# Experts of a mixture layer: token parts stacked in one matmul operand, longer weight runs, earlier loads, the first overflow block as a further round

**Profiler page.** One profiled execution on the slowest core, in us unless ns is written; L12 is line 12 of the kernel. 1 busy time (PEld: TensorE's weight loads), 2 busy tenths in 40 slices (PEclk: granted clock), 3 DMA queues, 4 the chain that ended last, 5 costly groups with the idle time before them and its releaser, 6 DMA issues.

```text
span 2764.5 us, 29856 instructions
## 1 busy us (share of the span) xinstructions
PE 2540.2 (92%) x11718; PEld 1916.5 (69%) x11718; DVE 1610.3 (58%) x1875; ACT 1211.5 (44%) x1279; POOL 117.8 (4%) x180
## 2 busy tenths in 40 slices
PE   3998999998999999789999899899789999999857
PEld 2786788885877776558888688778556666666535
DVE  6777665544667556453223345443378888888643
ACT  1323322224455545342222334442267777777532
POOL 1001000000000000000000100000011100110010
PEclk7999999999999999899999999999889999999979
DMA  7554455532222221112232232122389999999631
GB/s 260 183 183 152 153 175 174 177 110 65 77 61 77 77 77 61 46 61 92 92 106 84 84 96 77 54 76 84 132 301 376 378 374 375 375 376 379 227 118 54
DMA packets 332278, 447.70 MB, mean 162 GB/s; under 512 B 13936, under 2 KB 222732, under 8 KB 332172
## 3 DMA queue, kind: packets, MB, share of 16 engines
q1 hardware_dynamic: 323084, 416.84, 44.5%
q0 software_dynamic: 5344, 18.09, 2.0%
q10 hardware_dynamic: 3744, 11.27, 1.1%
HBM read 429.40 MB, written 16.78 MB: 161 GB/s over the span
## 4 chain that ended last, share of the span: by engine, by line
PE 86%; DVE 6%; issue 3%; ACT 3%; DMA 1%; POOL 0%; SPq 0%; POOLq 0%; DVEq 0%; ACTq 0%
PE pj L1851 19%; PE pj L1853 18%; PE pj L1852 18%; PE M L2051 4%; PE M L2053 4%; PE M L2052 4%; PE M L1841 3%; PE pj L2051 2%; PE pj L2053 2%; PE pj L2052 2%; PE M L1950 1%; DVE acc L1193 1%; DMA raw<-in_ada_w_dram 1%; PE M L2040 1%; ACT L780 1%
## 5 line engine op out<-in xcount | busy, mean ns | idle before, releaser
L1851 PE MATMUL pj<-h_hi,w_hi 128*128 128x512 f32 x1600 | 644.9, 403 | 34.6 <-DVE h_lo L1244 15.1
L1201 DVE TENSOR_TENSOR w_lo<-raw,w_hi 128x1024 fp32r<-128x1024 f32 (+1 forms) x300 | 358.5, 1228 | 501.8 <-ACT w_hi L770 501.1
L1852 PE MATMUL pj<-h_lo,w_hi 128*128 128x512 f32 x1600 | 628.1, 393 | 0.0
L1853 PE MATMUL pj<-h_hi,w_lo 128*128 128x512 f32 x1600 | 628.1, 393 | 0.0
L1493 DVE TENSOR_TENSOR ew_lo<-eraw,ew_hi 128x2048 fp32r<-128x2048 f32 x198 | 451.2, 2295 | 102.2 <-ACT ew_hi L906 102.0
L906 ACT ACTIVATE ew_hi<-eraw 128x2048 fp32r<-128x2048 f32 x198 | 378.8, 1917 | 144.9 <-PE pj L2053 63.5
L770 ACT ACTIVATE w_hi<-raw 128x1024 fp32r<-128x1024 f32 (+1 forms) x300 | 298.2, 1036 | 203.4 <-PE pj L1853 142.2
L1851 PEld LDWEIGHTS pj<-h_hi,w_hi 128*128 128x128 f32 x1600 | 303.9, 190 | 108.2 <-issue 45.8
L1853 PEld LDWEIGHTS pj<-h_hi,w_lo 128*128 128x128 f32 x1600 | 303.3, 190 | 65.8
L1852 PEld LDWEIGHTS pj<-h_lo,w_hi 128*128 128x128 f32 x1600 | 304.1, 190 | 63.1 <-issue 2.2
L2051 PE MATMUL M<-ew_hi,xgT_hi 128*64 128x512 f32 x528 | 211.2, 400 | 11.3 <-DVE xgT_lo L1498 6.4
(11 more groups left out here) (432 smaller groups left out, 3005.9 us busy)
## 6 DMA issues: line engine op xcount, KB each, us to landing
eraw<-in_w_dram SPq DMA_DIRECT2D x198, 1024.0 KB, 8.5
raw<-in_ada_w_dram SPq DMA_DIRECT2D x48, 1024.0 KB, 5.2
raw<-in_f_w_in_dram SPq DMA_DIRECT2D x44, 1024.0 KB, 5.0
raw<-in_w_in_dram SPq DMA_DIRECT2D x20, 1024.0 KB, 5.1
raw<-in_f_w_out_dram SPq DMA_DIRECT2D x16, 1024.0 KB, 5.2
raw<-in_m_w_in_dram SPq DMA_DIRECT2D x16, 1024.0 KB, 5.3
raw<-in_a_w_in_dram SPq DMA_DIRECT2D x12, 1024.0 KB, 5.2
y_rows<-ytok ACTq DMA_DIRECT2D x33, 256.0 KB, 5.6
```

The source lines that it names most:

```text
L1201: V.send(TN(w_lo[:, q % 4, 0:z - b, :], raw[:, n % 3, b - s0:z - s0, :], w_hi[:, q % 4, 0:z - b, :].bitcast(F32), ALU.subtract), s("lo_rea ...
L1851: mm(o, wh, hi[:, k, :], start=k == 0, stop=False)
L1852: mm(o, wh, lo[:, k, :], start=False, stop=False)
L1853: ins = mm(o, wl, hi[:, k, :], start=False, stop=k == G["nk"] - 1)
```

**Starting point.**

- time, median of 3 runs: 2767.21 us (2766.16 to 2768.5)
- span of the profiled execution: 2764.5 us
- TensorE busy: 2540.2 us (92%)
- VectorE busy: 1610.3 us (58%)
- ScalarE busy: 1211.5 us (44%)
- HBM read / written: 429.40 MB / 16.78 MB
- expert weight loads: 198 of 1 MB, median 8.5 us from issue to landing
- ScalarE, high part of one unit (L906): 1917 ns, 198 times
- VectorE, low part of one unit (L1493): 2295 ns, 198 times
- TensorE, one matmul of w1 or w3 (L2051 to L2053), 64 columns of tokens, 512 of weights: 393 to 400 ns, 528 times each line
- TensorE, weight loads for them: 135 ns

**Reference program.**

```python
def swiglu_expert_block(xb, e):          # xb (rows, 1024) float32; 32 experts, D_EXPERT = 512
    return (jax.nn.silu(xb @ w1[e]) * (xb @ w3[e])) @ w2[e]

def hier_moe(h, w_grp, w_exp, w1, w3, w2):
    # T = 512 tokens: top-1 of 4 groups, then top-2 of its 8 experts; gate = softmax(top_l) * p_g
    ...
    A = T * TOP_K                        # 1024 assignments, sorted by expert id
    dest = pad_start[eid_s] + rank       # place of each assignment in its expert's block
    buf = jnp.zeros((P, D), xt.dtype).at[dest].set(xt[tok_s])
    ybuf = lax.map(expert_block, (buf.reshape(n_blk, MOE_BLOCK, D), blk_e)).reshape(P, D)
    contrib = ybuf[dest] * w_s[:, None]
    return jax.ops.segment_sum(contrib, tok_s, num_segments=T)

# second block, after the mixer:
x = x + merged @ w_out[i]
h = rmsnorm_2(x, g_ffn[i])
x = x + hier_moe(h, w_grp[i], w_exp[i], w1[i], w3[i], w2[i])
```

**Modification.** The high and the low part of the tokens lie side by side in one tile `xgT` of 128 columns. For w1 and w3 a step is two matmuls (times the high and the low weights), whose output has 128 rows: rows 0 to 63 are of the high tokens, rows 64 to 127 of the low ones. ScalarE copies the lower rows to `low_rows`, and one matmul with `fold` (an identity in its lower half) adds them to the upper rows, once for w1 and once for w3. This adds the product of low tokens and low weights, which the kernel before left out. w2 keeps three matmuls a step. A partition of a weight tile is filled with one run of 8 KB from DRAM instead of four of 2 KB; the order of h's columns in DRAM, and of the activations, follows. The first loads wait for the group before w_out instead of for its end, the splits of the first four units are put between the steps of the routing, the tiles move in SBUF, and the first overflow block is a further round (block NE, with the expert read from the routing table), so the loop over further blocks begins with the second.

```diff
...
-    with eng.If(count > 0):
-        body(0)
-        with eng.If(count > 1):
-            with eng.Fori(1, OVB) as j:
-                with eng.If(j < count):
-                    body(j)
+    with eng.If(count > 1):
+        with eng.Fori(1, OVB) as j:
+            with eng.If(j < count):
+                body(j)
...
-        xgT_hi = at("xgT_hi", 32, [P, 2, DT, BK], F32R)
-        xgT_lo = at("xgT_lo", 36, [P, 2, DT, BK], F32R)
-        eact = at("eact", 40, [BK, 2, DE])
-        a_hi = at("a_hi", 44, [P, 2, 4, BK], F32R)
...
+        eraw = [at(f"eraw{v}", kb, [P, 4 * DE]) for v, kb in enumerate((16, 24, 32, 40, 64, 72))]
+        ew_hi = at("ew_hi", 112, [P, 4, 4 * DE], F32R)
+        ew_lo = at("ew_lo", 144, [P, 4, 4 * DE], F32R)
+        xgT = at("xgT", 48, [P, 2, DT, 2 * BK], F32R)
...
+        low_rows = at("low_rows", 108, [P, 2, DE], F32R)
...
-                sp.wait_ge(s("subs_done"), groups[first["pg"] - 1]["end"])
+                sp.wait_ge(s("subs_done"), groups[group_no["up_b", 3]]["end"])
...
                     w = (I["w1_2"], I["w3_2"], I["w2_2"])[v // 2][0][bass.ds(e, 1)].rearrange("a k n -> (a k) n")
-                    w = w[512 * (v % 2):512 * (v % 2) + 512, :] if v < 4 else w[:, 512 * (v % 2):512 * (v % 2) + 512]
-                    sp.dma_start(eraw[:, slot, :, :], w.rearrange("(k p) n -> p k n", p=P)).then_inc(s(f"e_in{slot}"), 16)
+                    if v < 4:
+                        w = w[512 * (v % 2):512 * (v % 2) + 512, :].rearrange("(p k) n -> p (k n)", k=4)
+                    else:
+                        w = w.rearrange("(p k) n -> p (k n)", k=4)[:, 2048 * (v % 2):2048 * (v % 2) + 2048]
+                    sp.dma_start(eraw[slot][:, :], w).then_inc(s(f"e_in{slot}"), 16)
...
+                e_first = sp.value_load(ovt[0:1, 0:1], min_val=0, max_val=NE - 1)
+                for v in range(6):
+                    sp.wait_ge(s("elo_ready"), unit_no(NE, v) - 5)
+                    load(e_first if v < 4 else NE - 1, v, raw_slot(1, v))
+                for v in range(2):
+                    sp.wait_ge(s("elo_ready"), unit_no(NX, v) - 5)
+                    load(e_first, 4 + v, raw_slot(1, v))
...
+            V.send(g.memset(fold[0:BK, :].bitcast(F32), 0.0))
...
+            gather_next(NE, 0)
...
+            V.send(A(fold[BK:P, :], ident[BK:P, BK:P], ACT.Copy))
...
             def x_high(e, b):
                 act.wait_ge(s("e_turned"), e + 1)
-                A(xgT_hi[:, b, :, :], M[:, b, :].rearrange("p (k t) -> p k t", t=BK), ACT.Copy).then_inc(s("e_xhi"), 1)
-
-            def expert_silu(e, b, done):
+                A(xgT[:, b, :, 0:BK], M[:, b, :].rearrange("p (k t) -> p k t", t=BK), ACT.Copy).then_inc(s("e_xhi"), 1)
+
+            def gate_low_rows(done):
                 act.wait_ge(s("e_units"), done)
+                A(low_rows[BK:P, 0, :], M[BK:P, 2, :], ACT.Copy).then_inc(s("e_low"), 1)
+
+            def up_low_rows(done):
+                act.wait_ge(s("e_units"), done)
+                A(low_rows[BK:P, 1, :], M[BK:P, 3, :], ACT.Copy).then_inc(s("e_low"), 1)
+
+            def expert_silu(e, b):
+                act.wait_ge(s("e_folded"), 2 * e + 1)
                 A(esg[:, b, :], M[0:BK, 2, :], ACT.Silu).then_inc(s("e_sg"), 1)
...
+                    if v == 0:
+                        expert_silu(e - 1, 1 - par)
                     if v == 1:
+                        up_low_rows(unit_no(e - 1, 4))
                         x_high(e, par)
                     if v == 3 and not first_round:
                         rows_of(e - 2, par, None if isinstance(e, int) and e < 4 else (e - par - 2) * 8)
                     if v == 5:
-                        expert_silu(e, par, unit_no(e, 2))
+                        gate_low_rows(unit_no(e, 2))
                         act_high(e - 1, 1 - par)
...
+                    if t == 2:
+                        for v in range(4):
+                            expert_high(v, v, v, 16, None)
...
-                    V.link(A(htok[:, t % 2, :], pj[:, 2 * (t % 2):2 * (t % 2) + 2, :].rearrange("p a b -> p (a b)"),
+                    V.link(A(htok[:, t % 2, :].rearrange("q (h k p) -> q h p k", h=2, k=4),
+                             pj[:, 2 * (t % 2):2 * (t % 2) + 2, :].rearrange("q h (p k) -> q h p k", k=4),
...
-                for v in range(4):
-                    expert_high(v, v, v, 16, None)
                 x_high(0, 0)
-                expert_silu(0, 0, 2)
+                gate_low_rows(2)
                 act_round(1, 1, True)
...
+                act_round(NE, 0, False)
+                expert_high(unit_no(NX, 0), raw_slot(1, 0), split_slot(1, 0), arrivals(NX, 0), unit_no(NX, 0) - 3)
+                expert_silu(NE, 0)
+                expert_high(unit_no(NX, 1), raw_slot(1, 1), split_slot(1, 1), arrivals(NX, 1), unit_no(NX, 1) - 3)
+                up_low_rows(unit_no(NE, 4))
+                rows_of(NE - 1, 1, 16 * (NE // 2 - 1))
+                act_high(NE, 0)
+                expert_rows(NE, 0, slice(BK * NE, BK * NX), 6 * NX, s("y_out0"), 8 * NE)
...
             def x_low(e, b):
                 dve.wait_ge(s("e_xhi"), e + 1)
-                TN(xgT_lo[:, b, :, :], M[:, b, :].rearrange("p (k t) -> p k t", t=BK), xgT_hi[:, b, :, :].bitcast(F32),
-                   ALU.subtract).then_inc(s("e_xlo"), 1)
-
-            def expert_act(e, b, done):
-                dve.wait_ge(s("e_units"), done)
+                TN(xgT[:, b, :, BK:2 * BK], M[:, b, :].rearrange("p (k t) -> p k t", t=BK),
+                   xgT[:, b, :, 0:BK].bitcast(F32), ALU.subtract).then_inc(s("e_xlo"), 1)
+
+            def expert_act(e, b):
+                by_k = lambda a: a.rearrange("q (p k) -> q p k", k=4)
+                dve.wait_ge(s("e_folded"), 2 * e + 2)
                 dve.wait_ge(s("e_sg"), e + 1)
-                TN(eact[:, b, :], esg[:, b, :], M[0:BK, 3, :], ALU.mult).then_inc(s("e_act"), 1)
+                TN(eact[:, b, :].rearrange("q (k p) -> q p k", k=4), by_k(esg[:, b, :]), by_k(M[0:BK, 3, :]),
+                   ALU.mult).then_inc(s("e_act"), 1)
...
-                        expert_act(e - 1, 1 - par, w3_done)
+                        expert_act(e - 1, 1 - par)
...
+                expert_low(0, 0, 0)
+                expert_low(1, 1, 1)
...
+                expert_low(2, 2, 2)
...
-                for w in range(4):
-                    expert_low(w, w, w)
+                expert_low(3, 3, 3)
                 x_low(0, 0)
...
-                hi, lo = (xgT_hi, xgT_lo) if v < 4 else (a_hi, a_lo)
-                o = M[0:BK, 2 + v // 2, :] if v < 4 else pj[0:BK, v - 2, :]
-                k0 = 4 * (v % 2) if v < 4 else 0
-                for k in range(4):
-                    first_, last = k == 0 and (v >= 4 or v % 2 == 0), k == 3 and (v >= 4 or v % 2 == 1)
-                    mm(o, hi[:, b, k0 + k, :], ew_hi[:, slot, k, :], start=first_, stop=False)
-                    mm(o, hi[:, b, k0 + k, :], ew_lo[:, slot, k, :], start=False, stop=False)
-                    ins = mm(o, lo[:, b, k0 + k, :], ew_hi[:, slot, k, :], start=False, stop=last)
+                if v < 4:
+                    half = v % 2
+                    for k in range(4):
+                        xk, c = xgT[:, b, 4 * half + k, :], slice(DE * k, DE * k + DE)
+                        mm(M[:, 2 + v // 2, :], xk, ew_hi[:, slot, c], start=k + half == 0, stop=False)
+                        ins = mm(M[:, 2 + v // 2, :], xk, ew_lo[:, slot, c], start=False, stop=k + half == 4)
+                else:
+                    for k in range(2):
+                        ah, al = a_hi[:, b, 2 * (v - 4) + k, :], a_lo[:, b, 2 * (v - 4) + k, :]
+                        for n in range(2):
+                            o, c = pj[0:BK, 2 + n, :], slice(D * k + 512 * n, D * k + 512 * n + 512)
+                            mm(o, ah, ew_hi[:, slot, c], start=v + k == 4, stop=False)
+                            mm(o, ah, ew_lo[:, slot, c], start=False, stop=False)
+                            ins = mm(o, al, ew_hi[:, slot, c], start=False, stop=v + k == 6)
                 ins.then_inc(s("e_units"), 1)
+
+            def fold_low_rows(e, which):
+
+                pe.wait_ge(s("e_low"), 2 * e + which + 1)
+                mm(M[0:BK, 2 + which, :], fold[:, :], low_rows[:, which, :], start=False, stop=True,
+                   skip_group_check=True).then_inc(s("e_folded"), 1)
...
+                    if v == 2:
+                        fold_low_rows(e, 0)
+                    elif v == 4:
+                        fold_low_rows(e, 1)
...
```

More of the change, by code:

```diff
@@ L38 @@
 NB = NE + OVB
+NX = NE + 1
 EPS = 1e-6
@@ L300, in build @@
         dlast = at("dlast", 199.75, [P, 2, 8])
-        htok = at("htok", 16, [P, 2, D])
-        xg = at("xg", 24, [BK, 2, D])
-        xgT_hi = at("xgT_hi", 32, [P, 2, DT, BK], F32R)
-        xgT_lo = at("xgT_lo", 36, [P, 2, DT, BK], F32R)
-        eact = at("eact", 40, [BK, 2, DE])
-        a_hi = at("a_hi", 44, [P, 2, 4, BK], F32R)
[L308 to L315, removed]
```

(86 more changed lines are left out.)

**Estimate beforehand.** TensorE was taken to bound the rounds before, transfers perhaps the rounds after. 46 us from 32 rounds of 16.7 us, 16 from the overflow block and about 1 from earlier loads: 2767 - 63 = 2704 us, range 2675 to 2738.

**After the run.** Change in run time: -1.8%.

The kernel after takes 2718.77 us, the median of 4 runs (2717.9 to 2719.13), beside 2767.23 us before: a ratio of 0.9824, 95% interval 0.9812 to 0.9836, so 48.5 us less. The forecast was 2704 us. The profiled execution has a span of 2717.3 us, 47.2 us less than before.

A forecast was written before the change was run, and what follows sets the result against it.

The forecast's parts named there:

- What bounds the rounds before: Expert rounds of the kernel before: TensorE busy all the time, 18.14 us a round, with the DMA queues already full.
- The assumed 405 GB/s: Weight transfers in the expert rounds: 8 KB runs raise the rate from 375 to 405 GB/s, a round of 16.8 us.
- The round of 16.7 us: Expert rounds after the change: 16.7 us each instead of 18.14, so 32 rounds give back 46 us.
- TensorE's work with the stall before the fold: TensorE in a round: 58 matmuls at 13.3 us, 14.9 with the transposes, plus up to 1 us of stall.
- the stall at up to 1 us: TensorE before the fold: the copy stands behind a 1.9 us split, with only 1.8 us of matmuls to fill it.
- The overflow block and the earlier loads: Overflow block: 33.2 us by itself, 16.7 as a round, 16 us less; earlier loads and splits: about 1 us less.

**Why the prediction was right in its direction and too low by 15 us.**

**The main cause.** The kernel became 48.5 us faster, and 63 were forecast. In the kernel before, TensorE filled a round of 72 matmuls and two sets of transposes, 18.15 us, without a gap. Stacking the high and low tokens in one operand leaves 58 matmuls, and the round falls to 16.95 us, if the weights come fast enough. With three matmuls a step put back, and all else as changed, it is 18.15 us again and the kernel takes 2751.2 us, against 2718.8 with the stacked operand. This gain of 32 us needs the 8 KB runs as well: with the stacked operand and 2 KB runs the kernel takes 2746.1 us, so 27 of the 32 us are gone. The other 16.8 us of the 48.5 come with the overflow block as a round and the earlier loads. In the kernel before, two bounds lay on top of each other, TensorE at 18.15 us and the transfers at 6.81 MB / 377 GB/s = 18.06 us; each half of the change lifted one, and only both together show in the time.

**What bounds the rounds before: right.** The prediction put TensorE first and said that the queues were full, so that the long runs must raise the rate if the round is to get shorter. They do: up to 424 to 429 GB/s between gathers where it had been 396 or less, and 397 to 398 GB/s on average where it had been 375 to 376.

```profile
GB/s 351 424 421 342 418 390 378 346 421 421 381 379 426 424 342 424 421 359 415 426 400 370 429 424 331 428 426 378 381 421 421 333 423 421 347 415 421 406 360 429
```

(The kernel after, 2100 to 2300 us in 40 slices.) The assumed 405 GB/s was a little too high: when the loop was loosened, by making the fold's and the activations' small results earlier, most rounds were 17.0 to 17.3 us, which is 6.81 MB at 394 to 401 GB/s. The Trainium skill ("DMA: Bandwidth & Descriptors", section "Why small descriptors are slow (HBM only)") tells of a fixed cost of about 3 cycles for each packet, beside one cycle for each 32 bytes. By that, packets of 2 KB take 67 cycles for 64 and packets of 8 KB 259 for 256, which is an estimated 3.4% less time for each byte. The direction agrees, but the measured step from 377 to 399 GB/s is 6%. The same page, in "Measured (HBM→SBUF, 128 partitions, SWDGE, issued from GpSimd)", has 425 GB/s for a load of 16 MB by one core; the slices of 424 to 429 GB/s agree.

**The round of 16.7 us: the step that was mis-sized.** It measured 16.95 us, with a mean of 17.06. The prediction's two highest prices for it were TensorE's work with the stall before the fold (the matmul that adds the low tokens' rows to the high ones), 14.9 + 1 = 15.9 us, and the transfers at 405 GB/s, 16.8 us; the 16.7 us came from the transfers. What set the round was the other path, and that was 1 us longer than priced. The prediction saw that the fold waits for a copy behind a split of 1.9 us and put the stall at up to 1 us. It is 1.85 us, since the copy stands behind three splits, the rows of y and their store. In this order they take ScalarE 7.98 us from the event that starts them, TensorE's last matmul of w2; with 8.98 us of TensorE from the fold back to that event they close a loop of 16.96 us. Adding up one engine's work cannot show this: TensorE has 15.1 us of it a round. That 16.7 us came within 2% all the same is luck: the transfers' bound, about 17.1 us, happens to lie right beside the loop. What the mean has above 16.95 us lies in two rounds of 18.54 us with a lowered clock. Over 29 rounds, 31.3 us came back; over 32 that is 35 us, not 46. These 11 us are most of the 15 that are missing; 3.4 more lie behind the experts, as said below.

**What sets the round after: a loop, with the transfers right behind.** With one megabyte of 6.8 less to load in each round (half of w1 is left out) and the same instructions, the kernel still takes 2718.8 us, so the transfers do not set its round. With the copy for the first fold alone moved ahead of the last split, TensorE waits instead for the low part of the activations, the round is 16.87 us, and the time stays at 2719.6 us. With the activations' parts moved as well, the first rounds run at 16.2 to 16.6 us, and then the loads fall behind and the rounds take 17.0 to 17.3 us; the time is 2719.5 us, also because the last block took 4.1 us longer than in the kernel after, at a lowered clock. With both, small results early and fewer bytes, the rounds run at 16.3 to 16.4 us to the end and the time is 2697.7 us.

**The overflow block and the earlier loads: right.** The overflow block was put at 16 us and the earlier loads at 1. With three matmuls a step and everything else changed the kernel is 16.8 us faster than before, and in that kernel the rounds have the length of before, so this is the worth of these parts together. No run changed one of them alone. In the trace of the kernel after, block 2's transposes come 2.4 us earlier, and the stretch from block 31's transposes to the last rows of y, in which the overflow block lies, is 16.8 us shorter, 1.1 of them by block 31's own round.

**Not in the sum.** The part behind the experts became 3.4 us longer, though its own work did not change. From the last rows of y to the first gather it is 5.95 us where it was 4.44. The first norm behind it shows another third of the loss:

```profile
2664.93 9.06 PE L1841 MATMUL M<-y,ones 128*128 128x512 f32 x16 [2.19 <-ACT y L804]
```

(before) and

```profile
2615.96 10.15 PE L1876 MATMUL M<-y,ones 128*128 128x512 f32 x16 [2.19 <-ACT y L817]
```

(after). The granted clock over the 60 us after the gathers began was 0.73 before and 0.68 after. What keeps it lower was not tried.

**What to carry to other kernels.**

When an engine is full and the DMA queues are full too, treat both as bounds and price each: divide the bytes of a round by the best rate that a whole round has shown, gathers and stores included, not by the peak between them. When engines come close to each other in busy time, sum the loops and not the engines: from the event that frees a buffer, through everything that stands in front of the small result on an engine with a fixed order, to the event again; then put small results that a full engine waits for ahead of large ones, and look for the next path of the same length at once. If lifting either of two bounds alone changes nothing, lift both before giving either up.

**What the runs showed of the hardware.**

- Loads of 1 MB on 128 partitions, with the gathers and stores beside them, moved 375 to 377 GB/s with runs of 2 KB, in three kernels, and 397 to 399 GB/s with runs of 8 KB where these were asked for as fast as they came or nearly so. At the same 375 GB/s the DMA share was 1.05 with 2 KB runs and 1.00 with 8 KB runs, and 8 KB runs still reached 397 to 399 GB/s at a share of 1.01: a full queue row by itself does not tell how much room is left.
- The granted clock fell now and then after a wait that had passed without harm in most rounds. In the round shown below, TensorE had idled 1.84 us ahead of the fold, as in every round, and the next matmuls started 0.43 us apart instead of 0.23, until about 2110 us (granted clock 0.50 from 2107.0 to 2109.5 us, the lower of its two levels, 1.2 of 2.4 GHz); the round was 1.6 us longer. The kernel after had two such rounds, the one with the copy moved forward five.

```profile
2106.56 0.62 PE L2100 MATMUL M<-low_rows,fold 128*64 128x512 f32 x1 [1.84 <-ACT low_rows L927]
2106.97 0.63 PE L2085 MATMUL M<-ew_hi,xgT 128*128 128x512 f32 x1
2107.40 0.63 PE L2086 MATMUL M<-ew_lo,xgT 128*128 128x512 f32 x1
```

- Reordering columns inside a copy or product costs time: ScalarE's copy of 128x1024 out of PSUM went from 1.02 to 1.92 us when it wrote the columns in the new order, one element here and the next 128 further, and VectorE's product of 64x512, reordered in the same way, from 0.67 to 1.07 us. With the plain order put back (and 2 KB runs) they took 1.02 and 0.67 us again.
